# mem loaded in place of x's low parts, smaller first loads, and the gate branch's squares folded earlier

## The diff under test

`xT` becomes two tensors, `xh` and `xl`. `memT` now lies where `xl` lies. It is loaded in four quarters of 512 KB, issued by ScalarE's queue after v1's chunks 1, 3, 5 and 7 are used, and `mem` is laid out in memory in quarters. VectorE waits for mem's squares before it writes low parts over it. The ring's two slots are no longer taken. At the start x's loads become pieces of two tiles each behind the weight chunk of the same number, and the first six chunks of xr0 are loaded singly. Four small loads of GpSimd's queue are issued after half of x's high parts are made. GpSimd folds `y_sq` before k1's powers, and the step that sums them on TensorE (`RSS_C`) moves two chunks back in the order.

```diff
-RSS_C = Y_C + 5
+RSS_C = Y_C + 7
-MEM_C = [max(AT[("v1", j)], FIRST["v1"] + 6 + 2 * j) for j in range(KC)]
-MSS_C = LAST["xk"] - 4
+MEM_C = [AT["v1", j | 1] + 6 + 2 * (j % 2) for j in range(KC)]
+MSS_C = LAST["xk"] - 3
-HALVED = [("xr0", 0), ("d1", KF // KT // 2 - 1)]
-X_LOADS = {0: (KT, 6), 2: (6, 10), 4: (10, KD)}
+HALVED = [("xr0", 0), ("xr0", 1), ("xr0", 2), ("d1", KF // KT // 2 - 1)]
+X_LOADS = {1: (2, 4), 2: (4, 6), 3: (6, 8), 4: (8, 10), 5: (10, KD)}
-MEM_FROM = (FIRST["v1"] + 6, FIRST["v1"] + 14)
...
-    if _c in MEM_FROM:
-        _s, _before = _take(MEM_C[4 * len(MEM_SLOT) + 3] + 2, ("mem", len(MEM_SLOT)))
...
-        xT = at(28.875, "xT", [P, KD, XW], F32R)
+        xh, xl = at(28.875, "xh", [P, KD, S], F32R), at(44.875, "xl", [P, KD, S], F32R)
+        memT = at(44.875, "memT", [P, KD, S])
...
-                    sp.dma_start(memT[n][:, :, :], A["mem"][:, KD // 2 * n:KD // 2 * (n + 1), :]).then_inc(mem_in[n], 16)
...
-            pool.dma_start(onehot[:, :], A["onehot"]).then_inc(bias_src_in, 16)   # and rel, valid, share
...
             pool.wait_ge(cols_in, 16)
+            pool.wait_ge(x_hi, KD // 2)
+            pool.dma_start(onehot[:, :], A["onehot"]).then_inc(bias_src_in, 16)   # and rel, valid, share
...
-            powers("k0", "k1")
+            powers("k0")
             pool.wait_ge(y_squared, 1)
             fold(y_sq, RT, y_sum, y_summed)
-            powers("r")
+            powers("k1", "r")
...
-            for j in range(KC):
+            for j in range(KC - 2):
                 add_squares(j, tok_sq, 2, mem_sq, mem_added)
-            powers("o1", "mem", "xk")
+            powers("o1")
+            for j in range(KC - 2, KC):
+                add_squares(j, tok_sq, 2, mem_sq, mem_added)
+            powers("mem", "xk")
...
+                for n in range(4):
+                    if c == AT["v1", 2 * n + 1] + LEAD:
+
+                        act.wait_ge(w_used, AT["v1", 2 * n + 1] + 1)
+                        act.dma_start(memT[:, 4 * n:4 * n + 4, :].rearrange("p k t -> p (k t)"), A["mem"][n]).then_inc(mem_in[n], 16)
                 for j in range(KC):
                     if c == MEM_C[j] + LEAD:
 
                         act.wait_ge(w_used, AT[("v1", j)] + 1)
-                        act.wait_ge(mem_in[j // 4], 16)
+                        act.wait_ge(mem_in[j // 2], 16)
...
                 for j in range(KC):
                     if c == MEM_C[j] + LEAD:
+
+                        dve.wait_ge(mem_sq, j + 1)
                         split_input(j, mem_pair(j), mem_hi, mem_lo, "mem_norm")
```

More of the change, by code:

```diff
@@ L204 @@
 LAST_OF = {pair_of(c): c for c in range(END)}
-MEM_FROM = (FIRST["v1"] + 6, FIRST["v1"] + 14)
-SLOT, AFTER, LOADED, MEM_SLOT, MEM_AFTER = {}, {}, [], [], []
+SLOT, AFTER, LOADED = {}, {}, []
 _open, _loads = sorted((c, s) for s, c in OPENS.items()), {}
@@ L219 @@
 for _c in range(END):
-    if _c in MEM_FROM:
-        _s, _before = _take(MEM_C[4 * len(MEM_SLOT) + 3] + 2, ("mem", len(MEM_SLOT)))
-        MEM_SLOT.append(_s)
-        MEM_AFTER.append(_before)
     _b = pair_of(_c)
@@ L286, in one @@
         return 1
-LO = S
-XW = LO + S
 WIDE_AT = {c: n for n, c in enumerate(c for c, (g, _) in enumerate(ORDER) if g in WIDE)}
@@ L330, in build @@
         head, srcT = src[:, 0:NB + KT * S], src[:, NB:NB + KD * S].rearrange("p (k t) -> p k t", t=S)
-        memT = [at(PLACES[s], f"memT{i}", [P, KD // 2, S]) for i, s in enumerate(MEM_SLOT)]
         def work(kb, name, shape):
@@ L374, in build @@
         joined, half_ready = sem("joined"), sem("half_ready")
-        cols_in, x_in, mem_in = sem("cols_in"), [sem(f"x_in{i}") for i in range(len(X_LOADS) + 1)], [sem(f"mem_in{i}") for i in range(2)]
+        cols_in, x_in, mem_in = sem("cols_in"), [sem(f"x_in{i}") for i in range(len(X_LOADS) + 1)], [sem(f"mem_in{i}") for i in range(4)]
         bias_src_in, small_in, gates_in = sem("bias_src_in"), sem("small_in"), sem("gates_in")
@@ L444, in mem_pair @@
         def mem_pair(j):
-            return memT[j // 4][:, KT * (j % 4):KT * (j % 4 + 1), :]
+            return memT[:, KT * j:KT * (j + 1), :]
         def split(ap):
@@ L483, in open_slot @@
                         sp.wait_ge(w_used, LAST["xv"] + 1)
[L484 to L489, removed]
                 else:
@@ L494, in _ @@
             for c, (g, i) in enumerate(ORDER):
-                if c in MEM_FROM:
-                    n = MEM_FROM.index(c)
-                    open_slot(MEM_SLOT[n], MEM_AFTER[n])
-                    sp.dma_start(memT[n][:, :, :], A["mem"][:, KD // 2 * n:KD // 2 * (n + 1), :]).then_inc(mem_in[n], 16)
                 weight, col0, tiles = GROUPS[g]
@@ L538, in _ @@
             pool.memset(sel[DH:P, 1:2], 1.0).then_inc(const_ready, 1)
-            pool.dma_start(onehot[:, :], A["onehot"]).then_inc(bias_src_in, 16)
-            pool.dma_start(rel[:, :], A["rel_bias"]).then_inc(bias_src_in, 16)
-            pool.dma_start(valid[:, :], A["valid"]).then_inc(small_in, 16)
-            pool.dma_start(share[:, :], A["share"]).then_inc(small_in, 16)
             pool.wait_ge(const_ready, 2)
@@ L578, in _ @@
             pool.wait_ge(cols_in, 16)
+            pool.wait_ge(x_hi, KD // 2)
+            pool.dma_start(onehot[:, :], A["onehot"]).then_inc(bias_src_in, 16)
+            pool.dma_start(rel[:, :], A["rel_bias"]).then_inc(bias_src_in, 16)
+            pool.dma_start(valid[:, :], A["valid"]).then_inc(small_in, 16)
+            pool.dma_start(share[:, :], A["share"]).then_inc(small_in, 16)
             pool.wait_ge(x_lo, KD)
@@ L676, in first_wide @@
                     to = [acc[b][:, :] for b, _ in BANKS["xr0"]]
-                    x_h, x_l = ([xT[:, k, o + b * P:o + (b + 1) * P] for b in range(TB)] for o in (0, LO))
+                    x_h, x_l = ([x[:, k, b * P:(b + 1) * P] for b in range(TB)] for x in (xh, xl))
                     pe.wait_ge(hi_ready, k + 1)
@@ L698, in wide @@
                     for b in range(TB):
-                        x_h, x_l = (xT[:, t, o + b * P:o + (b + 1) * P] for o in (0, LO))
+                        x_h, x_l = (x[:, t, b * P:(b + 1) * P] for x in (xh, xl))
                         to = acc[BANKS[g][b][0]][:, :]
@@ L911, in split_tile @@
             def split_tile(t, src, hi, gain):
-                act.activation(xT[:, t, 0:S], src, ACT.Copy, scale=col(gain, t)).then_inc(hi, 1)
+                act.activation(xh[:, t, :], src, ACT.Copy, scale=col(gain, t)).then_inc(hi, 1)
             def split_input(j, src, hi, gain):
@@ L1233, in split_tile @@
                 dve.wait_ge(hi, t + 1)
-                dve.scalar_tensor_tensor(out=xT[:, t, LO:XW], in0=src, scalar=col(gain, t), in1=xT[:, t, 0:S].bitcast(F32),
+                dve.scalar_tensor_tensor(out=xl[:, t, :], in0=src, scalar=col(gain, t), in1=xh[:, t, :].bitcast(F32),
                                          op0=ALU.mult, op1=ALU.subtract).then_inc(lo, 1)
@@ L1608 @@
     common |= {"cols": np.ascontiguousarray(np.concatenate([columns(x) for x in vectors], axis=1)), "onehot": onehot,
-               "rel_bias": np.ascontiguousarray(a["rel_bias"]), "mem": tiles(a["mem"][0])}
+               "rel_bias": np.ascontiguousarray(a["rel_bias"]), "mem": np.ascontiguousarray(tiles(a["mem"][0]).reshape(P, 4, -1).transpose(1, 0, 2))}
     common |= {n: np.ascontiguousarray(a[n][0].transpose(1, 0, 2)) for n in ("gate_a_w", "gate_x_w")}
```

## The program it belongs to

```python
h = rmsnorm(x, attn_norm[l]);  proj = h @ w_in[l]               # 2048 -> 5120
q, k, v, xr, yr = split(proj)
o_attn = rmsnorm(diff_attention(q, k, v, rel_bias, lam), da_subln[l]) * (1.0 - lam_init)
h_rnn  = rg_lru_branch(xr, ...)
o_rnn  = rmsnorm(h_rnn * jax.nn.gelu(yr), rnn_out_norm[l])
x = x + concatenate([o_attn, o_rnn]) @ w_out[l]
# cross-attention: m = rmsnorm(mem, mem_norm[l]); k from m @ xk_w, v from m @ xv_w
x = x + memory_cross_attention(rmsnorm(x, xattn_norm[l]), mem, ...)
g, u = split(rmsnorm(x, ffn_norm[l]) @ w_gate_up[l])
x = x + (silu(g) * u) @ w_down[l]
```

## Baseline

| what | before |
|---|---|
| median of 3 runs | 625.96 us |
| the profiled execution | 626.63 us, span 624.7 us on the slowest core (617.7 to 624.7) |
| TensorE busy | 534.3 us (86%) |
| moved by DMA | 198.71 MB, mean 318 GB/s |
| the chain that ended last | TensorE 54%, DMA 40%, GpSimd 2% |
| TensorE's first wide matmuls (L701), idle before | 2.0 us, released by VectorE's low part of x |
| GB/s in slices 10 to 16 of 40 (15.6 us each) | 338 247 203 244 256 313 353 |

### Profiler output for the unedited kernel

How to read it: one execution, slowest core, us unless ns; L and a number is a source line. 1 busy time by engine, 2 the same in 40 slices (tenths; PEclk the granted TensorE clock), 3 DMA queues, 4 the chain that set the end, 5 groups by cost and what they waited for, 6 DMA issues and landing times.

```text
span 624.7 us, 6236 instructions; the slowest of 8 cores (617.7 to 624.7 us)
## 1 busy us (share of the span) xinstructions
PE 534.3 (86%) x2462; PEld 279.3 (45%) x2462; DVE 181.9 (29%) x284; ACT 186.1 (30%) x311; POOL 57.6 (9%) x71
## 2 busy tenths in 40 slices
PE   3999999999999999999999999677676676766666
PEld 2876766667576566565634433122121221221121
DVE  2876356375742883254140000000000000000000
ACT  4925685747335772234122111000000000000000
POOL 3040030120401330013010000000000000000000
PEclk9899999999989999999999999999999999999999
DMA  8999999999767699999999999999999999999995
GB/s 244 331 315 330 331 315 340 335 330 338 247 203 244 256 313 353 333 322 338 328 327 345 343 333 330 321 345 346 337 333 338 324 338 343 338 326 338 326 338 208
DMA packets 29093, 198.71 MB, mean 318 GB/s; under 512 B 3288, under 2 KB 4184, under 8 KB 5768
## 3 DMA queue, kind: packets, MB, share of 16 engines
q1 hardware_dynamic: 27648, 195.31, 93.2%
q0 software_dynamic: 752, 2.27, 1.6%
q10 hardware_dynamic: 664, 0.73, 0.3%
HBM read 197.38 MB, written 0.92 MB: 317 GB/s over the span
## 4 chain that ended last, share of the span: by engine, by line
PE 54%; DMA 40%; POOL 2%; ACT 1%; DVE 1%; issue 1%; SPq 0%; ACTq 0%; DVEq 0%
PE acc L713 19%; DMA raw_X<-in_w_gate_up 16%; DMA raw_R<-in_w_gate_up 11%; PE acc L701 10%; PE acc L702 9%; PE acc L703 9%; DMA raw_R<-in_w_down 6%; DMA raw_X<-in_w_down 5%; DMA raw_R<-in_w_in 2%; PE acc L726 1%; PE aux L732 1%; PE aux L743 1%; PE aux L788 1%; PE aux L789 1%; POOL sq L571 1%
## 5 line engine op out<-in xcount | busy, mean ns | idle before, releaser
L713 PE MATMUL acc<-raw_R,x2T 128*64 128x512 f32 x544 | 126.2, 600 | 34.0 <-DMA raw_R<-in_w_gate_up 33.8
L701 PE MATMUL acc<-w_hi,xT 128*128 128x512 f32 x252 | 105.1, 417 | 2.0 <-DVE xT L1234 2.0
L702 PE MATMUL acc<-w_lo_R,xT 128*128 128x512 f32 x252 | 100.1, 397 | 0.0
L703 PE MATMUL acc<-w_hi,xT 128*128 128x512 f32 x252 | 99.9, 396 | 0.0
L1578 DVE TENSOR_TENSOR w_lo_R<-raw_R,w_hi 128x1024 fp32r<-128x1024 f32 x63 | 78.7, 1261 | 62.0 <-ACT w_hi L1209 61.8
L713 PEld LDWEIGHTS acc<-raw_R,x2T 128*64 128x64 f32 x544 | 36.0, 136 | 113.5 <-issue 69.7
L1552 DVE TENSOR_TENSOR hT<-gate,acc 128x256 f32<-128x256 f32 x11 | 4.6, 422 | 228.7 <-ACT gate L1183 228.7
L1209 ACT ACTIVATE w_hi<-raw_R 128x1024 fp32r<-128x1024 f32 x63 | 64.6, 1048 | 15.1 <-DMA raw_R<-in_w_in 11.9
L701 PEld LDWEIGHTS acc<-w_hi,xT 128*128 128x128 f32 x252 | 48.1, 191 | 28.9 <-issue 14.4
L1178 ACT ACTIVATE accs<-acc,rs 128x512 f32<-128x512 f32 x22 | 15.1, 687 | 147.9 <-PE acc L713 142.5
L703 PEld LDWEIGHTS acc<-w_hi,xT 128*128 128x128 f32 x252 | 48.1, 191 | 11.0
(11 more groups left out here) (209 smaller groups left out, 415.4 us busy)
## 6 DMA issues: line engine op xcount, KB each, us to landing
raw_R<-in_w_gate_up SPq DMA_DIRECT2D x64, 1024.0 KB, 33.3
raw_R<-in_w_in SPq DMA_DIRECT2D x39, 1024.0 KB, 26.9
raw_R<-in_w_out SPq DMA_DIRECT2D x16, 1024.0 KB, 10.0
raw_X<-in_w_gate_up SPq DMA_DIRECT2D x16, 1024.0 KB, 33.6
raw_R<-in_w_down SPq DMA_DIRECT2D x16, 1024.0 KB, 33.8
raw_W<-in_w_gate_up SPq DMA_DIRECT2D x8, 1024.0 KB, 32.6
raw_R<-in_xk_w SPq DMA_DIRECT2D x4, 1024.0 KB, 5.8
raw_R<-in_xv_w SPq DMA_DIRECT2D x4, 1024.0 KB, 13.4
```

The source lines that it names most:

```text
L701: pe.matmul(to, x_h, hi[:, k, :], start=first, stop=False)
L702: pe.matmul(to, x_h, lo[:, k, :], start=False, stop=False)
L703: mm = pe.matmul(to, x_l, hi[:, k, :], start=False, stop=last)
L713: mm = pe.matmul(bank(g)[k * T:(k + 1) * T, :], stationary(g, tiles[n]), raw_of(c)[:, k, :], start=i == 0, stop=n >= len(tiles) - KT)
```

## Expected

The prediction took TensorE's freeing of slots as the limit from 150 to 220 us, then full DMA to the end; 4.7 + 1.0 + 1.6 = 7.3 us off 626.0 gave 618.7 us, range 615.0 to 623.0.

## Timing with the edit

Run time stayed within half a per cent, up by 0.46%.

The changed kernel takes 629.37 us in the median, against 626.64 us for the kernel before in the same runs: 1.0046 times as long, with a 95% interval of 1.0028 to 1.0065. The forecast was 618.7 us. In some runs the cores of one die run at a lower clock and the kernel takes longer, up to 663 us; the ratios leave the longest of these out.

The account below looks back on a forecast made before the run.

Parts of the forecast that it names:

- What bounds the kernel: From about 220 us to the end DMA is full; between 150 and 220 us its queue waits for slots TensorE frees.
- mem's slots: Slots held by mem's two 1 MB loads from 133 and 156 us, given back: 0.5 MB ahead at 220 us, 1.6 us.
- The forecast's own way to a slower time: mem's four loads land late, ScalarE stalls before the splits, TensorE idles 2 us, then half clock; two stalls give 630 us.
- The start: At the start, TensorE's 2.0 us wait for x's second pair shrinks about 1 us, with 256 KB less ahead of it.
- The fold: Gate branch, 165 us on: folding before k1's powers removes 1.3 us of TensorE idle and 3.4 us of half-clock loss, 4.7 us.

## Looking back

### Why the prediction was wrong

The forecast was a gain of 7.3 us, from 626.0 to 618.7 us; measured was a loss, 629.4 against 626.6 us. The main cause of the slower time is mem's new arrangement: `mem` in four loads in the place of the low parts of x, and its splits moved in the order. With it alone the kernel took 1.0050 of the time before (625.27 against 622.45 us, 3.1 us by the ratio), where a gain of 1.6 us had been forecast. The new start (x and the first weights in smaller pieces, GpSimd's four small loads issued later) adds a loss of 1.9 us: the whole change took 1.0046 of the time before, and with the old start put back 1.0015. A gain of 1.0 us had been forecast for it. The earlier fold of the gate branch's squares alone took off 4.0 us (0.9936), and isn't enough.

**What bounds the kernel: right in kind, wrong in place.** The forecast took DMA as full from 220 us on, so that the end is that point plus the bytes to come. The queue still waits for slots behind that. On the same core of both kernels the first of xq's four loads is issued when TensorE frees a slot, at 231.73 us before and at 236.92 us after; in this view the columns are start, length and what was issued, the first row is before, the second after:

```profile
231.73 7.34 SPq L512 DMA_DIRECT2D raw_R<-in_xq_w  x4
```

```profile
236.92 7.34 SPq L495 DMA_DIRECT2D raw_R<-in_xq_w  x4
```

This core is the fastest before and the slowest after. In the mean of the eight cores the issue moved from 233.2 to 236.3 us, the 3.1 us by which TensorE is late there.

Before, DMA had just enough in hand to stay full across this point. After, it had run ahead and then stood idle: loaded were 67.5 MB by 220 us against 66.4, and 77.2 by 255 us against 77.8 (means of eight cores). The missing 0.6 MB is 1.9 us at 330 GB/s, near the 2.5 us by which the mean core ends later. So the point to watch was TensorE's progress at about 235 us.

**mem's slots (1.6 us forecast): failed, and the main cause.** The forecast gave the two slots that mem no longer takes a lead of half a megabyte at 220 us, and took that lead off the end. The lead was there and larger (1.1 MB in the mean of the cores; 67.5 MB were loaded by 220 us with mem's arrangement alone too), and brought nothing. mem's old slots were back in the ring by the issue of xq's loads anyway, since the last of mem was split at about 228 us. The early lead was spent at that wait. Even with most of the stalls of the next paragraph taken away, mem in place stood at 1.0013 of the time before (0.9997 to 1.0029), no gain that can be seen.

What cost time is a step that the forecast didn't look at: `MEM_C` moved mem's splits to the odd chunk straight ahead of a wide chunk, and the buffer that mem now shares with its low parts makes VectorE wait for ScalarE's square. ScalarE's 1.5 us and VectorE's 2.0 us then stand between the weights and TensorE, which waits 1.0 and 1.9 us more on each of the eight cores. With every split one chunk later these waits shrank from 2.9 to 0.5 us and the time from 1.0050 to 1.0013. With the square made first they shrank to 1.3 us and the time to 1.0036. With VectorE's wait alone, at the old places, they were 0.4 us and the time 0.9987. The place does most of it; the wait makes it worse there.

The forecast's own way to a slower time had TensorE stalled in this stretch too, but by mem's loads coming late. They landed in 5.4 to 9.3 us and nobody waited for them. The stall came from the order of work on two engines. The half clock that the forecast feared behind such a stall did come on some cores: eight of the 32 cores of the four kernels with the 2.9 us of waits ran at half clock for 3.4 us there, and none of the 40 cores of the other five kernels.

**The start (1.0 us forecast): failed.** The forecast looked at one wait, for x's second pair of tiles, and at nothing behind it. It also read that wait on the slowest core (2.0 us), where it was the shortest; the mean was 3.3 us. The second pair did come sooner: TensorE's first wait fell from 3.6 to 0.8 us on core 3. But the first eight chunks are bound by their bytes (DMA share 0.92 or more in the mean of the cores, in each stretch of 3 us from 3 us on). In the kernel before TensorE ran at half clock from 15 us on after its wait (granted 0.50 on core 3, that is 1.2 GHz) and was not short of data again; now it ran at full clock there, caught up with the loads and waited 1.5 and 3.6 us more. Full clock alone doesn't explain these waits: with the old start put back core 3 kept full clock too, and its waits were 1.9 us in all. The loads were slower, 293 against 346 GB/s between 15 and 18 us in the mean of the cores; by 24 us 6.3 MB were loaded, against 6.7 MB before and 6.8 MB with the old start put back. With only GpSimd's small loads put back the rate stayed low (262 GB/s), with the old start it was 343. So the slower loads come with the pieces of 256 and 512 KB where larger ones were; no run tells x's pieces, the weights' and their order apart. The Trainium skill, "DMA: Bandwidth & Descriptors", section "Bandwidth", advises to batch loads to 1 MiB or more; the trace agrees, at 262 to 293 against 343 GB/s.

The small loads have a share of their own. TensorE reached its first sum at 44.6 us in the changed kernel, at 43.7 us with the small loads alone put back, and at 42.6 us with the whole start undone. Six of the eight cores of the changed kernel fell to half clock between 30 and 39 us, at their longest wait, and none with the small loads put back. These times are from one profile of each kernel.

**The fold (4.7 us forecast): nearly right in size, 4.0 us measured alone, but partly by luck.** This is GpSimd folding the gate branch's squares before k1's powers. The wait of 1.3 us went away on every core. The half clock behind it, 3.4 us in the profile of before, was on one core of eight and was counted as if each had it. Part of it pays all the same, because the slowest core is the time: in the profiles of the five kernels with the old fold six of 40 cores dropped to half clock there, and the slowest core was among them each time; none of the 32 cores with the new fold did. But with the fold alone the mean of the eight cores fell by 2.8 us and the slowest core by 3.9 us, so only about 1 us lies in the slowest core. The wait explains 1.3 of the 2.8 us and the half clock 0.5 (3.4 us on 6 of 40 cores); for the last 1 us no cause is shown. It rests on three runs, and with mem in place the same fold was worth 2.2 us (from 1.0050 to 1.0015).

**Left open.** The three parts measured one by one give -4.0 + 3.1 + 1.9 = +1.0 us, the whole change 0.46% or 2.9 us. Each interval reaches about 1 us or more to either side, so this may be noise; or the fold is worth less once mem's stalls come behind it (with fold and mem together 1.0015, where the two ratios multiply to 0.9986). Why smaller pieces move slower (the page counts 7144 packets under 8 KB in the changed kernel and 6312 with the old start put back), and why one core drops its clock and another with the same idle time doesn't, wasn't settled either.

### What to carry to other kernels

When buffers are given back to a ring, find the last wait of the load queue for a slot before the loads stay full for good; only slots that are free there count, and an earlier lead in bytes is spent at that wait. A step moved by one place in a program-ordered engine can stand in front of the operand that the bottleneck needs next: look up what follows it on each engine, and what its new waits tie it to. Read a clock drop on all cores before counting it, and remember that a rare one on a single core still counts when the slowest core is the time.

### What the runs showed of the hardware

- Two low parts of mem take VectorE 0.87 us alone and 2.00 us when they start with GpSimd's add of the squares, while that add keeps its 1.28 to 1.30 us: VectorE is held up for the length of the add. By the Trainium skill, "SBUF — State Buffer", section "SBUF: two separate sides", a VectorE operation with two SBUF inputs and a GpSimd operation that reads SBUF lock each other out, and the first to start has the port pair for the whole of it. The trace agrees that one is held up by the other, with one of the two low parts (480 ns in the median) stretched to 1.60 us. On which goes first it is less clear: this low part is recorded as starting 0.04 us ahead of the add (226.62 against 226.66 us) and was the one held up, while in the kernel before one that started 0.14 us ahead (227.73 against 227.87 us) took its 0.48 us and the add took 1.49 us.
- The same idle time of 1.34 us was followed by half clock on core 6 (0.50 of full speed from 170 to 175 us) and by full clock on core 4; over five kernels half clock followed on six of 40 cores.
- From 15 to 18 us, loads in pieces of 256 and 512 KB moved 262 to 293 GB/s at a DMA share of 0.94 to 0.95, where larger ones moved 343 to 346 GB/s at 0.99 to 1.01.
